# First attention's grouped heads: scores as two rounded products of 128 rows

### Which function is being tuned?

```python
def attend(q, k, v):                       # softmax attention, 128 queries at a time
    ...
    s = jnp.einsum('bqgrd,bsgd->bgrqs', qi, k).astype(jnp.float32) * scale
    p = jax.nn.softmax(s, axis=-1).astype(v.dtype)
    return jnp.einsum('bgrqs,bsgd->bqgrd', p, v)

# ka, va: keys and values of the 8 latent heads (96 and 64 wide); kb, vb: the 2 grouped key heads (64 wide),
# each of which serves 4 of the 8 grouped query heads. _c: context alone, 256 keys; joined: 768 keys
out_lat = merge(attend(mla_q(cq_l, ...), ka, va),     attend(gqa_q(gq_l, ...), kb, vb))
out_ctx = merge(attend(mla_q(cq_c, ...), ka_c, va_c), attend(gqa_q(gq_c, ...), kb_c, vb_c))
```

### What does the change do?

For the grouped heads, each query tile of 64 rows becomes a tile of 128 rows: the rounded queries in one half of the partitions and their rest in the other. The keys, which already stand in both halves, become a rounded part and a rest. The scores are then two products of 128 rows in the rounded format, with the rounded keys and with their rests, added in PSUM. ScalarE makes the rounded parts (10 copies, put between the units 8 to 52), GpSimd the rests (10 subtractions). The new tiles lie over the latent heads' queries and keys, which get fixed places; a copy waits until the units that read those are through. Some semaphores are given back after the stage.

```diff
@@ Units.__init__ @@
+    ... beside={}
@@ Units.pe_scores @@
-        if nk <= 512:
+        if "low" in u:
+            k.pe.wait_ge(u["split"])
+            parts = [(s, slice(0, nk))] if nk <= 512 else [(s, slice(0, nk // 2)), (s + 1, slice(nk // 2, nk))]
+            for b, keys in parts:
+                to = k.ps[:, b, 0:keys.stop - keys.start]
+                k.T.matmul(to, u["q"], u["k"][:, keys], start=True, stop=False)
+                ins = k.T.matmul(to, u["q"], u["low"][:, keys], start=False, stop=True)
+            ins.then_inc(self.sc.sem, 1)
+        elif nk <= 512:
@@ Units.act_program, after the exponential of unit i @@
+            if i in self.beside:
+                act_split, x = self.beside[i]
+                act_split(x)
@@ even_mixer @@
-            QL = k.alloc(scope, 8, NL)
-            QC = k.alloc(scope, 8, NC)
-            K = k.alloc(scope, 8, NT)
+            QL, QC, K = k.place("mla_ql", HEADS, 8, NL), k.place("mla_qc", HEADS + 16384, 8, NC), k.place("mla_k", HEADS + 24576, 8, NT)
...
+            KP = k.place_pair("gqa_k", HEADS, 2, NT)
+            QG = k.place("gqa_q", HEADS + 24576, 8, NT, dt=F32R)
+            gh, gl = (k.event("gqa_" + n) for n in ("hi", "lo"))
+            splits = [("q", h) for h in range(5)] + [("k", 0), ("k", 1)] + [("q", h) for h in range(5, 8)]
+            def split(what, x):
+                if what == "k":
+                    return KG[:, x, :], KP.hi[:, x, :], KP.lo[:, x, :], 36
+                a, b = (slice(0, 64), slice(64, 128)) if x % 2 == 0 else (slice(64, 128), slice(0, 64))
+                return GR[a, x // 2, :], QG[a, x, :], QG[b, x, :], 6 * x + 6
+            def act_split(n):
+                src, hi, lo, units_before = split(*splits[n])
+                k.act.wait_ge(attend.sc.at(units_before))
+                k.A.activation(hi, src, ACT.Copy).then_inc(gh.sem, 1)
+            def pool_program():
+                for t in t_gqa:
+                    k.pool.wait_ge(t)
+                for n in range(len(splits)):
+                    src, hi, lo, units_before = split(*splits[n])
+                    k.pool.wait_ge(gh.at(n + 1))
+                    k.pool.wait_ge(gl.at(n))
+                    k.G.tensor_tensor(lo, src, hi.bitcast(F32), ALU.subtract).then_inc(gl.sem, 1)
...
-                        units.append(dict(q=GR[rows, h // 2, tb * 128:(tb + 1) * 128], k=KG[rows, g, 0:nk], nk=nk,
+                        units.append(dict(q=QG[:, h, tb * 128:(tb + 1) * 128], k=KP.hi[:, g, 0:nk], low=KP.lo[:, g, 0:nk],
+                                          split=gl.at(max(7, splits.index(("q", h)) + 1)), nk=nk,
...
+                           beside={i: (act_split, n) for n, i in enumerate((8, 14, 20, 26, 32, 38, 40, 42, 46, 52))})
...
+            pool_program()
...
-        for name in ("att_", "mla_", "latent_"):
+        for name in ("att_", "mla_", "latent_", "gqa_", "unit_"):
```

More of the change, by code:

```diff
@@ L70 @@
 TOP = 172000
+HEADS = 180192
 MORE = 94624
@@ L2074, with __init__ @@
 class Units:
-    def __init__(self, k, units, probs, turned, ready=(), values_ready=(), free=(), result=None):
-        self.k, self.units, self.probs, self.turned = k, units, probs, turned
+    def __init__(self, k, units, probs, turned, ready=(), values_ready=(), free=(), result=None, beside={}):
+        self.k, self.units, self.probs, self.turned, self.beside = k, units, probs, turned, beside
         self.ready, self.values_ready, self.free, self.result = ready, values_ready, free, result
@@ L2776, in even_mixer @@
             for h in range(8):
-                rows, g = slice(64 * (h % 2), 64 * (h % 2) + 64), h // 4
+                g = h // 4
                 for si, nk in ((0, NT), (1, NC)):
@@ L2787, in even_mixer @@
                            ready=t_mla + t_gqa, values_ready=[t_vm, t_v], free=[c_free] + t_mla + t_gqa,
-                           result=lambda i, b, m: k.V.tensor_scalar(units[i]["dst"], b[:, 0:64], m[:, 3:4], None, ALU.mult))
+                           result=lambda i, b, m: k.V.tensor_scalar(units[i]["dst"], b[:, 0:64], m[:, 3:4], None, ALU.mult),
+                           beside={i: (act_split, n) for n, i in enumerate((8, 14, 20, 26, 32, 38, 40, 42, 46, 52))})
             attend.pe_program()
@@ L2791, in even_mixer @@
             attend.dve_program()
+            pool_program()
             t_mix = attend.fin.at(len(units))
             attend.end()
+            gh.past(10)
+            gl.past(10)
         with ExitStack() as scope:
```

### What did one profiled run look like?

One profiled execution on the slowest core, in us unless ns is written; L12 is line 12 of the kernel. 1 busy time (PEld: TensorE's weight loads), 2 busy tenths in 40 slices (PEclk: granted clock), 3 DMA queues, 4 the chain that ended last, 5 costly groups with the idle time before them and its releaser, 6 DMA issues.

```text
span 3813.9 us, 50961 instructions
## 1 busy us (share of the span) xinstructions
PE 3692.4 (97%) x20580; PEld 3107.2 (81%) x20580; DVE 2357.7 (62%) x3602; ACT 1523.0 (40%) x2446; POOL 266.6 (7%) x209
## 2 busy tenths in 40 slices
PE   7999999999999998999999999999999999969999
PEld 4868778888888866788889986899977888748998
DVE  5446566765556346544488877888743344488886
ACT  3245443323234424323354445544432222475443
POOL 0000001860000010000000011000020000200000
PEclk8999999999999989999999999999999999999999
DMA  5200012333322201232233332233322232203332
GB/s 215 94 28 1 1 44 87 130 131 119 133 90 70 72 23 34 83 100 95 91 105 101 102 100 78 88 110 103 106 78 87 96 100 89 78 7 91 109 106 93
DMA packets 233145, 330.38 MB, mean 87 GB/s; under 512 B 14416, under 2 KB 151248, under 8 KB 232912
## 3 DMA queue, kind: packets, MB, share of 16 engines
q1 hardware_dynamic: 230320, 320.40, 26.1%
q10 hardware_dynamic: 2592, 6.74, 0.5%
HBM read 324.99 MB, written 2.10 MB: 86 GB/s over the span
## 4 chain that ended last, share of the span: by engine, by line
PE 84%; DVE 6%; ACT 2%; issue 1%; POOL 0%; ACTq 0%; DVEq 0%
PE ps L837 17%; PE ps L839 17%; PE ps L838 17%; PE ps L1749 5%; PE ps L1751 5%; PE ps L1750 5%; PE ps L2148 2%; PE ps L2133 1%; PE ps L2123 1%; PE ps L2124 1%; PE ps L2028 1%; PE ps L2029 1%; PE ps L2030 1%; PE ps L3241 1%; PE ps L3239 1%
## 5 line engine op out<-in xcount | busy, mean ns | idle before, releaser
L837 PE MATMUL ps<-t 128*128 128x512 f32 (+1 forms) x2608 | 953.1, 365 | 4.2 <-DVE t L3643 2.7
L838 PE MATMUL ps<-t 128*128 128x512 f32 (+1 forms) x2608 | 945.5, 363 | 0.0
L839 PE MATMUL ps<-t 128*128 128x512 f32 (+1 forms) x2608 | 944.5, 362 | 0.0
L436 DVE TENSOR_TENSOR t<-t 128x1024 fp32r<-128x1024 f32 (+2 forms) x454 | 538.1, 1187 | 292.9 <-ACT t L423 289.9
L423 ACT ACTIVATE t<-t 128x1024 fp32r<-128x1024 f32 (+2 forms) x454 | 458.0, 1010 | 627.0 <-PE ps L839 427.6
L837 PEld LDWEIGHTS ps<-t 128*128 128x128 f32 x2608 | 495.9, 190 | 87.4 <-issue 7.3
L838 PEld LDWEIGHTS ps<-t 128*128 128x128 f32 x2608 | 495.8, 190 | 77.3 <-issue 2.5
L839 PEld LDWEIGHTS ps<-t 128*128 128x128 f32 x2608 | 495.3, 190 | 76.9
L1749 PE MATMUL ps<-blocks_hi,t 128*128 128x256 f32 x1416 | 400.4, 283 | 13.9 <-ACT t L1778 11.0
L1751 PE MATMUL ps<-blocks_hi,t 128*128 128x256 f32 x1416 | 397.0, 280 | 0.0
L1750 PE MATMUL ps<-blocks_lo,t 128*128 128x256 f32 x1416 | 396.9, 280 | 0.0
(11 more groups left out here) (486 smaller groups left out, 5799.1 us busy)
## 6 DMA issues: line engine op xcount, KB each, us to landing
t<-w_up SPq DMA_DIRECT2D x88, 512.0 KB, 3.5
t<-w_ada SPq DMA_DIRECT2D x160, 256.0 KB, 3.2
t<-w_s_up SPq DMA_DIRECT2D x138, 256.0 KB, 3.6
raw_more<-w_s_up SPq DMA_DIRECT2D x126, 256.0 KB, 3.5
t<-w_s_up SPq DMA_DIRECT2D x44, 512.0 KB, 3.3
t<-w_down SPq DMA_DIRECT2D x32, 512.0 KB, 3.6
raw_more<-w_s_down SPq DMA_DIRECT2D x54, 256.0 KB, 2.7
t<-w_s_down SPq DMA_DIRECT2D x42, 256.0 KB, 2.6
```

Source lines behind the costliest of these rows:

```text
L436: k.V.tensor_tensor(lo, self.slot(self.raw_at[n])[:, 0:self.size(n)], hi.bitcast(F32), ALU.subtract).then_inc(self.lo_done.sem, 1)
L837: k.T.matmul(out, wh, hh, start=(i == 0), stop=False)
L838: k.T.matmul(out, wh, hl, start=False, stop=False)
L839: ins = k.T.matmul(out, wl, hh, start=False, stop=(i == len(kts) - 1))
```

### What were the times without the change?

| | |
|---|---|
| time, median of 3 runs | 3826.52 us (3816.03 to 3827.3) |
| time of the profiled execution | 3815.25 us |
| its span in the trace | 3813.9 us, mean granted TensorE clock 0.977 |
| busy TensorE, VectorE, ScalarE, GpSimd | 97%, 62%, 40%, 7% of the span |
| chain that ended last, on TensorE | 84% of the span |
| stretch 400 to 532 us: busy TensorE, VectorE, ScalarE, GpSimd | 132.00, 74.30, 63.22, 0.00 us |

### Did it help?

Run time went down by 1.0%.

| | before | after |
|---|---|---|
| time, median | 3823.03 us (3816.03 to 3827.3) | 3784.35 us (3778.11 to 3788.3) |
| ratio, 95% interval | | 0.9898 [0.9886, 0.991] |
| time of the profiled execution | 3815.25 us | 3781.81 us |
| its span | 3813.9 us | 3780.5 us |
| first grouped scores product | 396.75 us | 397.76 us |

The kernel is 1.0% faster. The grouped stretch is 34.0 us shorter, the latent heads ahead of it end 1.0 us later, and the next stage starts 33.0 us earlier; the span is 33.4 us shorter. So the two traces have nearly all of their difference in this stretch, and their mean granted clock is the same, 0.977.

The account below looks back on a forecast made before the run. TensorE was taken to bound the grouped heads; 32 wide units saving 20 us and 16 narrow ones 3.4 us gave 23 us, less 1 to 2 us for waits: 3804 us, range 3790 to 3814.

Parts of the forecast that it names:

- What bounds the stretch: Grouped heads of the first attention: TensorE's chain has no gap at clock 1.00; its shortened 2.97 us wide unit still bounds.
- The way to a slower end: Grouped heads: waits open gaps, TensorE's granted clock halves for some 60 us, adding about 30 us, near 3840 us; chance 0.04.
- The price of the format: Grouped scores: rounded products cost 0.17 us (384 columns) or 0.115 us (256), saving 0.62 us per wide, 0.21 per narrow unit.
- weight load that nothing hides: Grouped scores: the first product's extra 0.19 us stays after the change, making units 0.87 us (wide) and 0.42 us (narrow).
- the transposes as unchanged: Grouped heads: a wide unit's transposes still take 0.81 us within its 2.97 us TensorE step after the change.
- The added work: Ten ScalarE copies and ten GpSimd subtractions, about 2.2 us per subtraction of 768 columns, nearly all fall under preceding heads.
- The waits: Grouped heads, where a wide unit's scores stand beside a narrow unit's values: waits take 1 to 2 us off the saving.

### Why was the prediction wrong: the row count was left out of the sum?

**The measured outcome.** The kernel went from 3823.03 to 3784.35 us, a ratio of 0.9898 [0.9886, 0.991]. When 3804 us was forecast, the kernel before stood at 3826.52 us, the median of three runs; a fourth run made it 3823.03. The main cause of the gain is that TensorE's part of the grouped heads became shorter, from 139.85 to 105.84 us in the traces; the forecast makes it 21 to 22 us shorter, and it became 34.0 us shorter. About 20 to 22 us of these 34 come from the rounded format and 12 to 14 us from the 128 rows that hold the rounded queries and their rests, where 64 rows stood before. With the 128 rows alone, in plain float32, the stretch took 125.99 us and the kernel 3804.84 us; with the rounded format alone, on 64 rows, 117.84 us and 3795.34 us.

**What bounds the stretch: right.** The prediction had TensorE as the bound, before and after. It is busy for 139.44 of 139.85 us before and 105.36 of 105.84 us after, at a granted clock of 1.00 both times. The way to a slower end, gaps and then half the clock, did not come about.

**The price of the format: right.** The prediction put 0.17 us for a rounded product of 384 columns and 0.115 us for 256; the chain has 0.17 to 0.18 and 0.12 us. It made the saving 23 us from the scores, and the format alone, on 64 rows, saved 22.0 us. There the scores of a wide unit (128 queries of a head against 768 keys) took 0.37 + 0.17 + 0.17 + 0.18 = 0.89 us and those of a narrow one (256 keys) 0.31 + 0.12 = 0.43 us, where the prediction had 0.87 and 0.42. So its sum is that of a kernel which changes the format and stays on 64 rows.

**The step that failed.** The prediction read that a wide unit's first product takes 0.19 us more than its second, called it a weight load that nothing hides, and kept it for the rounded products of 128 rows as well. Of these 0.19 us, 0.14 went with the 64 rows: the first product takes only about 0.055 us more than its fellows now (0.23 us against 0.17 to 0.18). And it took the transposes as unchanged, at 0.81 us for a wide unit, where they fell to 0.66 us. Together this is 0.14 + 0.15 = 0.29 us in each of 48 units, 13.9 us, and the experiment with 128 rows alone in plain float32 measured 13.9 us. What the 64 rows cost their neighbours, and the 128 rows give back, was missing from the sum, not mis-sized.

The trace of before had it in plain sight. In the latent heads, which come ahead of the grouped ones, with the same kind of product on 96 rows, the first product took 0.70 us and the transposes 0.22 and 0.66 us; in the grouped heads, on 64 rows, 0.84, 0.37 and 0.81. Reading both halves of the attention side by side would have shown the price of 64 rows, and a change that ends them collects it.

The cost is not one of each 64-row product. With rounded products on 64 rows, the first takes 0.37 us and the next three 0.17 to 0.18, and then the first transpose is late. It falls due when TensorE goes over from 128 rows to 64 and when it goes back. The weight loads, which TensorE can run beside a product (the records marked PEld), show how. Two loads of the kernel before, with 64 rows:

```profile
451.06 0.29 PEld L2123 LDWEIGHTS ps<-t 64*128 64x128 f32 x2
...
452.55 0.20 PEld L2133 LDWEIGHTS ps<-t 128*128 128x128 f32 x2 [0.55 <-issue]
```

The same two of the kernel after, with the pieces of the chain that they serve:

```profile
423.19 0.19 PEld L2125 LDWEIGHTS ps<-gqa_k_hi,gqa_q 128*128 128x128 f32 x1
423.41 0.23 PE ps L2125
...
423.83 0.32 PEld L2142 LDWEIGHTS ps<-t 128*128 128x128 f32 x2
424.18 0.22 PE ps L2142 x2
```

On 64 rows both loads begin only 0.07 us ahead of their piece of the chain (451.13 and 452.62 us), on 128 rows 0.22 and 0.35 us ahead of it. With the rounded format on 64 rows it is 0.07 us again at both places. So the prediction's "weight load that nothing hides" was there, but it belongs to the change of height, comes a second time behind the scores, and is hidden on 128 rows. That the late load is the whole of the cost is argued from these starts and not tested by itself; why a change of height holds it back, no run shows. The Trainium skill's page "TensorEngine Tiling (Array Packing)", section "Key Properties", says: "Mode switching requires drain: Changing tiling mode (not just tile) drains the TensorE", and its section "Available Configurations" lists 64 rows as a mode of its own. The traces agree with such a drain and price it here at 0.14 us going over and 0.15 us going back; none of them shows the mode itself.

**The added work: nearly right.** A subtraction on GpSimd takes 1.82 us where 2.2 were forecast, a copy on ScalarE 0.84 us. The copies are not quite free: in the latent heads one of them (0.84 us at 345.48) pushed ScalarE's next work back, and the chain of the kernel after, from 320 to 350 us, leaves TensorE there:

```profile
344.40 0.87 issue
345.27 0.19 ACT t L2189
345.46 0.02 issue
345.48 0.84 ACT gqa_q L2792
346.32 0.03 issue
346.35 0.50 ACT t L2178
```

Here TensorE falls back by about 0.4 us against the kernel before (it is 0.45 us behind it at 341.92 and 0.82 us at 349.06 us), and the latent heads end 1.0 us later in all. With the copies and subtractions alone, and the old products, the kernel took 3817.28 us, ratio 0.9981 [0.997, 0.9992], so the added work costs no time that shows in the whole.

**The waits: right, in part by luck.** The prediction took off 1 to 2 us for waits where a wide unit's scores stand beside a narrow unit's values. There, once in each of the eight heads, the first product of a wide unit takes 0.44 to 0.45 us instead of 0.23: it waits for the exponential of two units ago, whose sum is read out just as the values before it end, so its weights are not there in time (in one head the sum is read out until 454.45 us, and weight load and product both start at 454.50 us). That is 0.21 x 8 = 1.7 us. But with the unit times that the prediction had summed, which are those of the rounded format on 64 rows, no such wait shows in the trace; only the shorter transposes and first products of the 128 rows brought them.

**What stays open.** The medians differ by 38.7 us, the traces by 33.4. The interval of the ratio is 34 to 44 us, so part of the gap may be the single profiled execution of before, which at 3815.25 us was its shortest. Both profiled executions had a mean granted clock of 0.977, while later runs of the kernel before had 0.973 to 0.977, and the longest went with the lowest. The kernel with the added work alone was also 5.5 us below the kernel before, and its grouped stretch is not shorter (139.91 us); its runs had 0.974 to 0.980, so part of that is the clock of other stretches. The fixed places of the tiles, the semaphores given back and the added instructions were not tried one by one.

### What carries over to other kernels?

When a product uses half the rows of the array and its neighbours use all of them, look at the neighbours too: compare the first product and the operation that follows with the same operations beside a taller product. Filling the rows, here with the rests of the rounded queries, pays for itself even with the same format: 13.9 us over 48 units. And when a change removes a kind of instruction, ask what it cost the operations on either side, not only what its own records show.

### What did the runs show of the hardware?

- Going from products of 128 rows to products of 64 and back cost 0.14 + 0.15 us each time, in plain float32 and in the rounded format, at a granted clock of 1.00. Products of 96 rows among products of 128 did not cost this: the first plain product of a wide unit took 0.70 us on 96 rows as on 128, and 0.84 us on 64. At both changes the weight load began only 0.07 us ahead of its piece of the chain, on 128 rows 0.22 and 0.35 us ahead.
- Within a run of 64-row products a rounded product of 384 columns took 0.17 to 0.18 us, as with 128 rows. The Trainium skill's page "TensorE: Matmul & The Clock Gate", section "Why this matters for your kernels", has a single product of 32 rows take as long as one of 128; for 64 rows the trace agrees, apart from the change of height.
- The two records of a plain product of 384 columns took 0.65 us, and the two rounded products of 128 rows that replace them 0.17 + 0.18 us.
- A product that is held by a semaphore until the product before it is through took 0.21 us more than one whose semaphore had come early (0.44 to 0.45 against 0.23 us, eight times).
